# Moving two weight loads ahead of a scatter wait, and five row loads onto ScalarE's queue, in a hybrid mixer and MoE layer

## The chip, the cores and the metric

One core of a Trainium2 chip runs the kernel in one launch. The metric is device microseconds of the whole execution, and lower is better. The kernel before was run three times; one further execution was recorded by the profiler, and all rows below are of that one.

## What is computed

The reference is one trunk layer over 128 context tokens and 512 latent tokens (640 in all, 1024 wide): attention and RWKV-7 heads side by side, an output projection, then a mixture of experts. Only the last part matters here:

```
# hier_moe: x is 640 x 1024, 16 experts with gate/up 1024 x 512 and down 512 x 1024
g_idx   = argmax(x @ router_c + b)                  # 1 of 4 groups
top_i   = top_k(softmax(the group's 4 fine logits), 2)
combine = one_hot(expert_id) * (g_w * top_w)        # two experts for each token
for e in range(16):
    hid = silu(x @ exp_gate[e]) * (x @ exp_up[e])
    out = out + combine[:, e] * (hid @ exp_down[e])
```

All operands are float32, so each of the three matrices of an expert is 2 MB.

## The kernel before, in words

**Tokens by expert.** The kernel doesn't multiply every token by every expert. GpSimd scatters each token's row (4 KB) twice, once for each of its two experts, into a table in HBM (`xg_d`, called gathered_tokens in the profile). It does so in three batches of token tiles: tiles 0 to 2, tile 3, and tile 4 (line 2175; one indirect DMA of 128 rows, 512 KB, for each tile and choice, so two for the last tile). The semaphores `scattered[0..2]` count them home. Which expert comes in which place of the order is computed by VectorE from the counts, and is there when `table_ok` is raised (line 2859, the integer table `plan_i`).

**Rounds.** The MoE is worked off in NR = 12 rounds of 128 rows. A list of quotas (CAPQ, in quarters of 32 rows) says how many rows of each expert fill a round. The first two experts are fixed (FIXED = (1, 0)) and the other fourteen are taken from the table, in the order of their counts. Round 0 holds 64 rows of each fixed expert. Round 1 holds 64 and 32 rows of the fixed experts and 32 of the third expert, the first that is read from the table. Round 2 is the rest of the third expert. So round 1 needs the gate, up and down weights of the third expert (`wg[2]`, `wu[2]`, `wd[2]`), and rows that the last scatter may have written.

**A round on the engines.** TensorE transposes the round's 128 rows (`x_turn`, line 2482), ScalarE copies the transposed rows out of PSUM (`x_out`, line 2244), TensorE multiplies by gate and then up (`products`, line 2488), ScalarE and VectorE form the hidden values (lines 2240, 2968, 2971), TensorE transposes these (`h_turn`, line 2506) and multiplies by down (line 2540). The results are stored by DMAs of ScalarE's queue (line 2268). TensorE's order is written out by hand: x_turn(r + 1) stands behind gate and up of round r, down(r - 1) behind that. x_turn(r) waits for the rows, gate_up(r) for the weights, each with a semaphore of its own.

**Buffers.** Three sets of weights are held. Expert n uses set n % 3 and is loaded when expert n - 3 has been multiplied for the last time (lines 2129 to 2141, in SyncE's queue). Rows of even rounds land in `xg[0]` and of odd rounds in `xg[1]`.

**The order in SyncE's queue ahead of round 1** (lines 2108 to 2128): the fixed experts' weights and round 0's rows; then waits for `h2_ok`, for `table_ok` and for `scattered[2]`; then round 1's rows (`load_rows`, line 1982, three DMAs: 256 KB, 128 KB, and 128 KB whose address is read from the table); then the third expert's gate (line 2125), up (line 2126) and down (line 2127), a constant (line 2128), and the loads for experts 3 and up. SyncE handles its instructions one after the other, so a wait holds all that stands behind it.

**The order in ScalarE's queue** (lines 2288 to 2310): x_out(0), the router's exponentials, h_out(0), then the waits for `table_ok` and `scattered[2]`, round 2's rows (one DMA of 512 KB), x_out(1), round 3's rows (two DMAs of 256 KB), and from there one load_rows(r + 3) in each round.

In the DMA views, q1 is SyncE's queue, q10 is ScalarE's, and q0 carries GpSimd's (software) DMAs.

Of the kernel before, what the change touches and what calls it, by code (L numbers as in the profile page):

```python
# [32 lines left out]
NG, EPG, NE = 4, 4, 16  # L33
# [3 lines left out]
FIXED = (1, 0)  # L37
# [102 lines left out]
def build(nc, x_prompt, x_sample, cache_k, cache_v, state_rwkv, c, c_ctx, w_mod, b_mod, norm1_g, norm2_g, w_in,  # L140
# [4 lines left out]
    with ctx:  # L145
        phase_sems = []

        def sem(name):
            one = nc.alloc_semaphore(name)
            phase_sems.append(one)  # L150
            return one
# [5 lines left out]
        def view(at, *shape):  # L157
            n = int(np.prod(shape))
            assert at + n <= 53000, (at, n)
            v = arena[:, at:at + n]  # L160
            if len(shape) == 1:
                return v
            names = "abcdef"[:len(shape)]
            return v.rearrange("p (%s) -> p %s" % (" ".join(names), " ".join(names)), **dict(zip(names, shape)))
# [121 lines left out]
        def landed(what):  # L286
            return 16 * turn_in_slot[what]
# [1628 lines left out]
        wu = [view(RING + j * PIECE, KT, FE) for j in (2, 3, 6)]  # L1916
        wd = [view(RING + j * PIECE, 4, D) for j in (7, 4, 0)]
        assert CB + HALF + 4 * D <= RING + PIECE and CB + 2 * HALF <= RING + PIECE and RING + 3 * PIECE <= CHM
        assert CHM + 2 * KT * 512 <= RING + 6 * PIECE and CHM + (NCH + 4) * CHUNK + HALF <= RING + 8 * PIECE
        ld_g, ld_u, ld_d = ([sem(f"{n}_{u}") for u in range(3)] for n in ("ld_gate_w", "ld_up_w", "ld_down_w"))  # L1920
# [6 lines left out]
        def up_of(e):  # L1927
            w = exp_up[0, e] if isinstance(e, int) else exp_up[0][bass.ds(e, 1)].squeeze(0)
            return w.rearrange("(p k) n -> p k n", p=P)

        def down_of(e):
            w = exp_down[0, e] if isinstance(e, int) else exp_down[0][bass.ds(e, 1)].squeeze(0)
            return w.rearrange("(p k) n -> p k n", p=P)

        PARTS = 1
        IN_PARTS = {"up": (1,), "down": (0, 1)}

        def in_parts(eng, dst, src, done):
            for i in range(PARTS):
                ks = slice(i * dst.shape[1] // PARTS, (i + 1) * dst.shape[1] // PARTS)  # L1940
                eng.dma_start(dst[:, ks], src[:, ks]).then_inc(done, 16)

        def landed(which, n):
            return 16 * (n // 3 + 1 + (PARTS - 1 if n % 3 in IN_PARTS.get(which, ()) else 0))

        def expert_at(eng, n):
            return eng.value_load(plan_i[0:1, n:n + 1], min_val=0, max_val=NE - 1)
# [28 lines left out]
        def load_rows(eng, r):  # L1976
            for n, c0, q0, nq in SEGS[r]:
                if n < len(FIXED):
                    src = xg_d[FIXED[n] * T + QROWS * q0:FIXED[n] * T + QROWS * (q0 + nq), :]
                else:  # L1980
                    src = xg_d[bass.ds(row_at(eng, n) + QROWS * q0, QROWS * nq), :]
                eng.dma_start(xg[r % 2][QROWS * c0:QROWS * (c0 + nq)], src).then_inc(ld_xg[r % 2], 16)
# [41 lines left out]
        scattered = [sem("scattered_0"), sem("scattered_1")]  # L2024
# [69 lines left out]
        with nc.Block() as block:  # L2094
            @block.sync
            def _(sp):
                load_wout(sp, 1)
                for tt in range(NTT):
                    src_x = x_prompt[0] if tt == 0 else x_sample[0, (tt - 1) * P:tt * P, :]
                    sp.dma_start(xs2[:, tt, :], src_x).then_inc(ld_x5, 16)  # L2100
                for a, i in enumerate((2, 1)):
                    for cc in range(2):
                        sp.dma_start(mod_cols[:, a, cc, :], mod_d[cc, D * i:D * (i + 1)].rearrange("(k p) -> p k", p=P),
                                     allow_slow_non_contiguous=True).then_inc(ld_cols, 16)
                for i, dst, done in ((2, gain2, ld_m2), (1, shift2, ld_m2), (3, gate2, ld_g2b)):
                    for cc in range(2):
                        sp.dma_start(dst[:, cc, :], mod_d[cc, D * i:D * (i + 1)].partition_broadcast(P)).then_inc(done, 16)
                sp.dma_start(wu[0], exp_up[0, FIXED[0]].rearrange("(p k) n -> p k n", p=P)).then_inc(ld_u[0], 16)
                sp.wait_ge(cat_ok, NTT)
                for n in range(2):  # L2110
                    sp.dma_start(wg[n], gate_of(FIXED[n])).then_inc(ld_g[n], 16)
                sp.wait_ge(scattered[0], 96)
                sp.wait_ge(scattered[1], 32)
                load_rows(sp, 0)
                sp.wait_ge(mix_mm, 2 * NTT)
                in_parts(sp, wu[1], up_of(FIXED[1]), ld_u[1])
                sp.wait_ge(attn_read, 1)
                in_parts(sp, wd[0], down_of(FIXED[0]), ld_d[0])
                in_parts(sp, wd[1], down_of(FIXED[1]), ld_d[1])
                sp.wait_ge(h2_ok, NTT)  # L2120
                sp.wait_ge(table_ok, 1)
                sp.wait_ge(scattered[2], 32)
                load_rows(sp, 1)
                e = expert_at(sp, 2)
                sp.dma_start(wg[2], gate_of(e)).then_inc(ld_g[2], 16)
                sp.dma_start(wu[2], up_of(e)).then_inc(ld_u[2], 16)
                sp.dma_start(wd[2], down_of(e)).then_inc(ld_d[2], 16)
                sp.dma_start(iota, consts[:, NCONST + 8 * C:]).then_inc(ld_iota, 16)
                order = sorted((3 * FIRST_ROUND[n] + (0, 1, 5)[k], n, k) for n in range(3, NE) for k in range(3))
                for _, n, k in order:  # L2130
                    r = LAST_ROUND[n - 3]
                    e = expert_at(sp, n)
                    if k == 0:
                        sp.wait_ge(g6_mm, r + 1)
                        sp.dma_start(wg[n % 3], gate_of(e)).then_inc(ld_g[n % 3], 16)
                    elif k == 1:
                        sp.wait_ge(u6_mm, r + 1)
                        sp.dma_start(wu[n % 3], up_of(e)).then_inc(ld_u[n % 3], 16)
                    else:
                        sp.wait_ge(y6_mm, r + 1)  # L2140
                        sp.dma_start(wd[n % 3], down_of(e)).then_inc(ld_d[n % 3], 16)
                def store(tt, half):
                    dst, cols = y_prompt[0] if tt == 0 else y_sample[0, (tt - 1) * P:tt * P, :], slice(512 * half, 512 * half + 512)
                    sp.dma_start(dst[:, cols], yA[tt][:, cols]).then_inc(st7, 16)

                for n, (tt, half) in enumerate(ORDER7):
                    sp.wait_ge(y7, n + 1)
                    store(tt, half)
                sp.wait_ge(over_ok, 1)
                more = n_over(sp)  # L2150
                with sp.If(more > 0):
                    sp.wait_ge(late_mm, 4)
                    sp.wait_ge(st7, 32 * NTT)
                    with sp.Fori(0, NOV) as j:
                        with sp.If(j < more):
                            e = sp.value_load(over_i[0:1, bass.ds(j + 1, 1)], min_val=0, max_val=NE - 1)
                            sp.wait_ge(o_gm, j + 1)
                            sp.dma_start(wg[OSLOT], gate_of(e)).then_inc(o_gate, 16)
                            sp.wait_ge(o_um, j + 1)
                            sp.dma_start(wu[OSLOT], up_of(e)).then_inc(o_up, 16)  # L2160
                            sp.wait_ge(o_ym, j + 1)
                            sp.dma_start(wd[OSLOT], down_of(e)).then_inc(o_down, 16)
                    sp.wait_ge(o_end, 1)
                    for tt, half in ORDER7:
                        store(tt, half)
                    sp.wait_ge(st7, 64 * NTT)
                sp.wait_ge(st7, 32 * NTT)
# [20 lines left out]
            def _(act):  # L2188
# [107 lines left out]
                h_out(0)  # L2296
                act.wait_ge(table_ok, 1)
                act.wait_ge(scattered[2], 32)
                load_rows(act, 2)
                x_out(1)  # L2300
                load_rows(act, 3)
# [36 lines left out]
            def _(pe):  # L2338
# [152 lines left out]
                def weights_landed(r, which):  # L2491
                    landed_ = {"gate": ld_g, "up": ld_u, "down": ld_d}[which]
                    for n, _, q0, _ in SEGS[r]:
                        if q0 == 0:
                            pe.wait_ge(landed_[n % 3], landed(which, n))

                def gate_up(r):
                    pe.wait_ge(xgT_ok, r + 1)
# [61 lines left out]
                for r in range(1, NR):  # L2560
# [6 lines left out]
                        h_turn(r)  # L2567
                    if r in BATCH_IN:
                        oh_turn(BATCH_IN[r])
                pe.wait_ge(ld_d[(NE - 3) % 3], landed("down", NE - 3))  # L2570
                pe.wait_ge(hT6_ok, STORED + 1)
                pe.wait_ge(yo_a, STORED)
                pe.wait_ge(yo_v, STORED)
# [1 line left out]
                h_turn(NR - 1)  # L2575
                late_half(STORED, 1)
                for n in (NE - 2, NE - 1):
                    pe.wait_ge(ld_d[n % 3], landed("down", n))
                pe.wait_ge(hT6_ok, NR)
                late_half(NR - 1, 0)  # L2580
                late_half(NR - 1, 1)
# [484 lines left out]
```

## Time and profile before

| what | us |
|---|---|
| three runs: median (lowest to highest) | 915.35 (911.78 to 916.19) |
| the profiled execution, its own time | 915.25 |
| its span, first to last instruction | 913.4 |
| TensorE busy, share of the span | 845.5, 93% |
| VectorE busy | 430.3, 47% |
| ScalarE busy | 251.6, 28% |
| GpSimd busy | 78.9, 9% |

The profiled execution's time is its span and 1.85 us around it. Lines such as L2488 are the lines of the kernel before. In a timeline or chain, the first column is the start in us from the start of the span, and the second the duration. An engine's name with a q (SPq, ACTq, POOLq) means its instruction queue: what it does to issue DMAs or to read registers. A bracket at the end of a timeline's line gives the idle time ahead of it on that engine and what ended it.

### The profile page before, as it was taken

Reading aid. Unit: us, or ns where it says so; the run is one execution under the profiler, and the core shown is the slowest. Engines: PE = TensorE matmul, PEld = TensorE weight load, DVE = VectorE, ACT = ScalarE, POOL = GpSimd, SP = SyncE. Lnnn points to the kernel's source line nnn. Section 1 sums busy time; section 2 is a strip of 40 time slices with the busy share of each in tenths; the row PEclk is TensorE's granted clock in tenths of the full one; section 3 lists DMA queues with packets and bytes.
Section 4 is the critical chain, followed back from the end, with each engine's and each line's share of the span. In section 5 each row is a group of like instructions: output and inputs, shape, how many; then the busy total and the mean of one; then the engine's idle time right before and its main releaser. Section 6 shows DMA issues by size and latency. Waiting matters only on the chain. (4 is left out here: it accounts for less than half of the span.)

```text
span 913.4 us, 19049 instructions
## 1 busy us (share of the span) xinstructions
PE 845.5 (93%) x8238; PEld 481.6 (53%) x8238; DVE 430.3 (47%) x868; ACT 251.6 (28%) x492; POOL 78.9 (9%) x126
## 2 busy tenths in 40 slices
PE   5999999999989995799989799997999998999997
PEld 3456555544556774788878555432334343433433
DVE  4321466223457886768895657662231000002248
ACT  5002221322588772233331312131111111011110
POOL 1270000000000001122221000310000000000040
PEclk9999999999999997899999899998999999999999
DMA  9999999573990001002321584398999999999993
GB/s 344 327 251 408 376 397 368 204 274 102 334 379 14 14 13 36 4 4 62 96 61 47 176 277 184 141 342 307 383 379 427 384 377 388 425 387 427 393 349 121
DMA packets 72677, 227.91 MB, mean 250 GB/s; under 512 B 10772, under 2 KB 15948, under 8 KB 66192
## 3 DMA queue, kind: packets, MB, share of 16 engines
q1 hardware_dynamic: 61120, 201.38, 59.3%
q10 hardware_dynamic: 7360, 13.59, 4.2%
q0 software_dynamic: 4112, 11.70, 3.8%
q8 instruction: 66, 1.08, 0.5%
q14 instruction: 19, 0.16, 0.1%
HBM read 166.98 MB, written 59.67 MB: 248 GB/s over the span
## 5 line engine op out<-in xcount | busy, mean ns | idle before, releaser
L2488 PE MATMUL ps<-arena 128*32 128x512 f32 (+2 forms) x832 | 172.4, 617 | 8.5 <-DMA arena<-in_exp_up_dram 3.9
L2488 PEld LDWEIGHTS ps<-arena 128*32 128x32 f32 (+2 forms) x832 | 60.1, 136 | 110.5 <-issue 109.0
L1012 PE MATMUL ps<-arena 128*128 128x128 f32 (+1 forms) x384 | 106.8, 435 | 0.0
L1012 PEld LDWEIGHTS ps<-arena 128*128 128x128 f32 x384 | 58.4, 190 | 50.6 <-issue 48.9
L2355 PE MATMUL ps<-arena 128*128 128x512 f32 x160 | 72.1, 596 | 2.0 <-PEq L1516 2.0
L2540 PE MATMUL ps<-arena 128*32 128x512 f32 (+2 forms) x368 | 70.7, 594 | 0.8 <-ACT arena L2258 0.8
L748 DVE SCALAR_TENSOR_TENSOR arena<-arena 128x128 f32<-128x128 f32 (+3 forms) x56 | 31.0, 553 | 70.3 <-ACT arena L655 68.8
L2968 DVE TENSOR_TENSOR arena<-arena,ps 128x512 f32<-128x512 f32 x12 | 8.2, 688 | 94.2 <-ACT arena L2240 94.2
L891 PE MATMUL ps<-arena 128*128 128x512 f32 (+1 forms) x160 | 52.4, 486 | 0.0
L2355 PEld LDWEIGHTS ps<-arena 128*128 128x128 f32 x160 | 29.1, 190 | 33.6 <-issue 33.6
L2540 PEld LDWEIGHTS ps<-arena 128*32 128x32 f32 (+2 forms) x368 | 24.1, 130 | 39.9 <-issue 39.1
L2971 DVE TENSOR_TENSOR arena<-arena,ps 128x512 f32<-128x512 f32 x12 | 8.3, 690 | 71.5 <-PE ps L2488 71.5
L891 PEld LDWEIGHTS ps<-arena 128*128 128x128 f32 x160 | 30.0, 189 | 21.2 <-issue 18.9
L1561 POOL COPY arena<-arena 64x256 f32<-64x256 f32 x40 | 21.2, 529 | 199.8 <-POOLq L1404 106.7
L2244 ACT ACTIVATE arena<-ps 128x1024 f32<-128x1024 f32 x12 | 12.3, 1023 | 89.1 <-PE ps L2482 89.1
L1347 DVE TENSOR_REDUCE arena<-ps 128x1 f32<-128x640 f32 x32 | 24.9, 819 | 16.9 <-PE ps L1104 16.9
L2183 POOL DMA_INDIRECT arena<-expert_outputs,back_i x10 | 9.7, 967 | 263.8 <-DMA expert_outputs<-arena 261.1
L1577 PE MATMUL ps<-arena 64*128 64x128 f32 x320 | 25.6, 306 | 5.9 <-PEq L1404 5.9
L1827 DVE TENSOR_TENSOR arena<-ps,arena 128x1024 f32<-128x1024 f32 x20 | 24.4, 1226 | 12.6 <-PE ps L1577 12.4
L1124 PE MATMUL ps<-arena 128*128 128x128 f32 x160 | 24.8, 287 | 5.7 <-ACT arena L1247 3.7
L2977 DVE COPY arena<-ps 128x512 f32<-128x512 f32 x10 | 6.9, 692 | 47.8 <-PE ps L2540 47.8
L1238 ACT ACTIVATE arena<-ps,arena 128x640 f32<-128x640 f32 x32 | 25.7, 804 | 7.9 <-DVE arena L1347 7.9
(402 smaller groups left out, 1311.7 us busy)
## 6 DMA issues: line engine op xcount, KB each, us to landing
gathered_tokens<-arena SPq DMA_DIRECT2D x16, 2560.0 KB, 21.2
arena<-in_exp_up_dram SPq DMA_DIRECT2D x16, 2048.0 KB, 24.4
arena<-in_exp_gate_dram SPq DMA_DIRECT2D x16, 2048.0 KB, 21.8
arena<-in_exp_down_dram SPq DMA_DIRECT2D x16, 2048.0 KB, 22.7
arena<-in_w_mod_dram SPq DMA_DIRECT2D x12, 2048.0 KB, 15.8
arena<-in_w_in_dram SPq DMA_DIRECT2D x4, 2048.0 KB, 14.0
arena<-in_x_sample_dram SPq DMA_DIRECT2D x8, 512.0 KB, 8.9
expert_outputs<-arena ACTq DMA_DIRECT2D x8, 512.0 KB, 11.7
```

What stands on the lines that cost most here:

```text
L748: ins = dve.scalar_tensor_tensor(o[:, a:b], r_[:, base + off:base + off + b - a], mu[0:m, k, e:e + 1], o[:, a:b], ALU.mult, ALU.add)
L891: mm = pe.matmul(ps[:, b + half, 0:w], hT[:, k, tt * P:(tt + 1) * P], ring_of(("qkv", half))[:, k, 0:w], start=(k == 0), stop=(k == KT - 1))
L1012: mm = pe.matmul(ps[:, b, 0:hi - lo], ring_of(what)[:, k, (e % 4) * P:(e % 4) * P + P], hT[:, k, lo:hi], start=(k == 0), stop=(k == KT - 1))
L1124: mm = pe.transpose(ps[:, 4 + y // 4, (y % 4) * P:(y % 4 + 1) * P], prob[:, g, y * P:(y + 1) * P], ident)
L1238: act.activation(prob[:, g], score_banks(g), ACT.Exp, bias=negmax[:, n:n + 1], accum_out=rsum[:, n:n + 1]).then_inc(exp_ok, 1)
L1347: dve.tensor_reduce(negmax[:, n:n + 1], score_banks(g), AX.X, ALU.max, negate=True).then_inc(max_ok, 1)
L1561: pool.tensor_copy(rows(u, 1 - w)[:, w, jh::2], heads[:, jh::2]).then_inc(ld_v[s % 2], 1)
L1577: mm = pe.matmul(ps[:, 2 * z + p, j * P:(j + 1) * P], both(rows(chm, p), z, s, j, B_), both(rows(chm, p), z, s, j, A_), start=True, stop=True)
L1827: dve.tensor_tensor(G[s % 2][:, z].rearrange("q (i y) n -> q i (y n)", y=2), ps[:, 2 * z:2 * z + 2, :].rearrange("q b (x n) -> q (b x) n", ...
L2355: mm = pe.matmul(ps[:, b, :], catT[k4][:, j, tt * P:(tt + 1) * P], wout[:, half, NC4 * k4 + j, :], start=(k4 == 0 and j == 0), stop=(k4 == ...
L2488: mm = pe.matmul(ps[c:c + m, b, :], xgT[:, k, c:c + m], w[n % 3][:, k, :], start=(k == 0), stop=(k == KT - 1))
L2540: mm = pe.matmul(ps[c:c + m, Y0 + half, :], hidT[:, k, c:c + m], wd[n % 3][:, k, half * 512:(half + 1) * 512], start=(k == 0), stop=(k == 3))
```

## The change

It does four things. SyncE issues the third expert's gate and up loads as soon as `table_ok` is raised, and waits for `scattered[2]` only behind them, ahead of the down load. Round 1's rows are no longer loaded by SyncE. ScalarE loads them, behind its own wait for `scattered[2]` and ahead of round 2's rows. And a helper that could split a weight load in parts, with PARTS = 1, is removed: the loads that it issued are issued directly, each as one DMA, as it did, and `landed` gives the same numbers as before.

```diff
-        PARTS = 1
-        IN_PARTS = {"up": (1,), "down": (0, 1)}
-
-        def in_parts(eng, dst, src, done):
-            for i in range(PARTS):
-                ks = slice(i * dst.shape[1] // PARTS, (i + 1) * dst.shape[1] // PARTS)
-                eng.dma_start(dst[:, ks], src[:, ks]).then_inc(done, 16)
-
-        def landed(which, n):
-            return 16 * (n // 3 + 1 + (PARTS - 1 if n % 3 in IN_PARTS.get(which, ()) else 0))
+        def landed(n):
+            return 16 * (n // 3 + 1)
...
                 sp.wait_ge(mix_mm, 2 * NTT)
-                in_parts(sp, wu[1], up_of(FIXED[1]), ld_u[1])
+                sp.dma_start(wu[1], up_of(FIXED[1])).then_inc(ld_u[1], 16)
                 sp.wait_ge(attn_read, 1)
-                in_parts(sp, wd[0], down_of(FIXED[0]), ld_d[0])
-                in_parts(sp, wd[1], down_of(FIXED[1]), ld_d[1])
+                for n in range(2):
+                    sp.dma_start(wd[n], down_of(FIXED[n])).then_inc(ld_d[n], 16)
                 sp.wait_ge(h2_ok, NTT)
                 sp.wait_ge(table_ok, 1)
-                sp.wait_ge(scattered[2], 32)
-                load_rows(sp, 1)
                 e = expert_at(sp, 2)
                 sp.dma_start(wg[2], gate_of(e)).then_inc(ld_g[2], 16)
                 sp.dma_start(wu[2], up_of(e)).then_inc(ld_u[2], 16)
+                sp.wait_ge(scattered[2], 32)
                 sp.dma_start(wd[2], down_of(e)).then_inc(ld_d[2], 16)
                 sp.dma_start(iota, consts[:, NCONST + 8 * C:]).then_inc(ld_iota, 16)
...
                 act.wait_ge(table_ok, 1)
                 act.wait_ge(scattered[2], 32)
+                load_rows(act, 1)
                 load_rows(act, 2)
                 x_out(1)
                 load_rows(act, 3)
...
-                            pe.wait_ge(landed_[n % 3], landed(which, n))
+                            pe.wait_ge(landed_[n % 3], landed(n))
```

## Rows read from the trace of the kernel before

**Rows 1.** The page, first line.
```profile
span 913.4 us, 19049 instructions
```

**Rows 2.** The chain of waits that ended last: start, us, what.
```profile
610.67 0.96 POOL gathered_tokens L2175
...
611.94 9.29 DMA gathered_tokens<-arena,slot_i
...
624.55 9.71 DMA arena<-in_exp_gate_dram
...
735.94 40.19 DMA arena<-in_exp_up_dram
```

**Rows 3.** Timeline of TensorE, parts from 621 to 830 us.
```profile
621.48 7.09 PE L2540 MATMUL ps<-arena 128*64 128x512 f32 x32 [0.78 <-ACT arena L2258]
629.66 1.16 PE L2482 MATMUL ps<-arena 128*128 128x128 f32 x8 [1.10 <-DMA arena<-gathered_tokens]
634.39 16.75 PE L2488 MATMUL ps<-arena 128*32 128x512 f32 x128 [3.57 <-DMA arena<-in_exp_gate_dram]
...
765.31 7.07 PE L2488 MATMUL ps<-arena 128*32 128x512 f32 x64
776.26 8.77 PE L2488 MATMUL ps<-arena 128*32 128x512 f32 x64 [3.88 <-DMA arena<-in_exp_up_dram]
...
816.05 13.94 PE L2488 MATMUL ps<-arena 128*32 128x512 f32 x128
```

**Rows 4.** Windows of 1 us on TensorE: busy, granted clock, DMA share, GB/s.
```profile
633.00:634.00 1.00, 0.00 (x0) 0.64 1.07 459
634.00:635.00 1.00, 0.61 (x4) 0.50 1.00 426
...
640.00:641.00 1.00, 1.00 (x12) 0.95 1.06 328
```

**Rows 5.** Timelines of VectorE, SyncE's queue and ScalarE, one after the other.
```profile
613.22 0.18 DVE L2859 CAST plan_i<-arena 128x32 int32<-128x32 f32 x1
...
556.79 0.81 SPq L2111 DMA_DIRECT2D arena<-in_exp_gate_dram  x2
...
621.30 2.46 SPq L1982 DMA_DIRECT2D arena<-gathered_tokens  x3
...
644.48 1.45 SPq L2135 DMA_DIRECT2D arena<-in_exp_gate_dram  x2
...
630.86 1.02 ACT L2244 ACTIVATE arena<-ps 128x1024 f32<-128x1024 f32 x1 [9.52 <-PE ps L2482]
```

**Rows 6.** Queues (packets, MB, share) in 612:614, 615.5:616, 616:622, 655:665.
```profile
q1 hardware_dynamic: 54, 0.85, 103.1%
...
q1 hardware_dynamic: 6, 0.10, 74.8%
q0 software_dynamic: 10, 0.04, 19.8%
...
q0 software_dynamic: 273, 0.99, 40.2%
q1 hardware_dynamic: 32, 0.26, 11.2%
...
q1 hardware_dynamic: 246, 3.51, 82.9%
q10 hardware_dynamic: 196, 0.73, 18.4%
```

**Rows 7.** Landings: L2175 in 580:593; L1982 in 630:640; L2111; L2135 in 640:650.
```profile
DMA to landing us min/median/max: 3.3/3.6/4.2
...
DMA to landing us min/median/max: 9.2/10.9/12.5
...
DMA to landing us min/median/max: 8.7/11.0/13.2
...
DMA to landing us min/median/max: 9.2/11.3/13.5
```

More of the change, by code:

```diff
@@ L2569, in _ @@
                         oh_turn(BATCH_IN[r])
-                pe.wait_ge(ld_d[(NE - 3) % 3], landed("down", NE - 3))
+                pe.wait_ge(ld_d[(NE - 3) % 3], landed(NE - 3))
                 pe.wait_ge(hT6_ok, STORED + 1)
@@ L2577, in _ @@
                 for n in (NE - 2, NE - 1):
-                    pe.wait_ge(ld_d[n % 3], landed("down", n))
+                    pe.wait_ge(ld_d[n % 3], landed(n))
                 pe.wait_ge(hT6_ok, NR)
```

## The prediction

> **What bounds the kernel now.** I read the chain of waits first, because it tells which wait sets the end. From 624.55 us on it runs: third expert's gate load, round 1's products, then TensorE from round to round, then one up load of 40.19 us issued at 735.94 [rows 2], and TensorE again to the tail. The tail (last results stored, gathered, summed) hangs on TensorE's last down products, so what moves TensorE moves the end.
>
> The timeline of TensorE shows how little is to be had. After down(0), which ends at 628.57, it waits 1.10 us for round 1's rows, transposes them, and waits 3.57 us for the third expert's gate weights; much later it waits 3.88 us for an up load [rows 3]. Nothing else of note stops it in the MoE.
>
> Why are rows and gate late? The last two scatters are started at 610.67 and 611.94, and the second lands 9.29 us later, at 621.23 [rows 2]. The first seven scatters, on idle queues, landed in 3.3 to 4.2 us [rows 7]. The table had been there since 613.40 (613.22 + 0.18) [rows 5]; SyncE got past its wait for the scatters, issued three row DMAs in 2.46 us from 621.30 [rows 5], and the gate load at 624.55, which took 9.71 us [rows 2].
>
> The decisive view is that of the DMA queues. From 612 to 614 the 16 DMA engines serve only q1 (54 packets in 2 us, 16 KB each, weights issued earlier); no scatter packet is served, though both scatters have been issued. From 615.5 q0 and q1 take turns, 10 packets to 6 in half a microsecond. From 616 to 622 q1 has only 32 packets left, and q0 finishes its remaining 273 [rows 6]. So the scatters landed at 621.23 because q1 ran dry. The change removes that.
>
> **The change part by part.**
>
> *Gate and up issued early.* Behind the table SyncE reads one register; between the last row DMA's end (621.30 + 2.46 = 623.76) [rows 5] and the gate issue (624.55) [rows 2] that took 0.8 us. So gate is issued at 613.40 + 0.8 = 614.2 instead of 624.55, up half a microsecond later. q1 is then still draining, so its 4 MB (256 packets of 16 KB) follow without a gap. They drain together with the scatters (next part) and so are there by about 631, before round 1 can use them: before, gate landed at 634.26 (624.55 + 9.71) [rows 2].
>
> *What they are moved past: POOL's scatters.* At 616 q0 has 273 packets to go [rows 6], and q1 now has 32 + 256 = 288. How fast does a queue of 4 KB packets move beside full weight traffic? From 655 to 665 q10 moved 196 packets beside 246 of q1 [rows 6]: 19.6 a microsecond. 273 / 19.6 = 13.9 us, so the scatters land at 616 + 14 = 630, not 621.23. Bounds: 621.23, if they weren't slowed at all; and 633, if all bytes of both queues must pass first, 0.26 + 4.2 + 0.99 MB [rows 6], at the 328 GB/s of the window from 640, in which rows and weights also mixed [rows 4]: 16.6 us. I take 630, the rate of the nearest row.
>
> *Rows of round 1 moved to ScalarE.* ScalarE has nothing to do ahead of x_out(1) (it idled 9.52 us [rows 5]), so the three issues cost its engine nothing; they are the same 2.5 us of issuing as in SyncE's queue [rows 5], and start at the scatters' landing as before. Before, rows were complete at 629.6 (x_turn(1) starts at 629.66 [rows 3]), 8.3 us after the issue of the first. Now the down load (2 MB), which was issued after them, goes out ahead of them in the other queue, and shares the engines with them. Beside full weight traffic ScalarE's row DMAs issued between 630 and 640 took 9.2 to 12.5 us [rows 7]. So the rows take between 8.3 us (no slower) and about 12.5 us; down's 2 MB will have passed before that and I take 10. Rows at 630 + 10 = 640. Round 2's rows go out 3 us after, and aren't needed before round 1's products are done. Down isn't needed until after round 2's products. Both are hidden.
>
> *Round 1's start.* Before, x_turn(1) took 1.16 us from 629.66 [rows 3], and ScalarE's copy 1.02 from 630.86 [rows 5]: products could have begun at 632.0, that is 2.3 after the rows, and began at 634.39 only because of gate. Now gate is there, but TensorE has idled since 628.57, 11.5 us. Before, with one transposition between 628.57 and 634.39, the granted clock was down to 0.50 (1.2 of 2.4 GHz) when products began, and was back at 0.95 in the window from 640 [rows 4]. It will be at 0.50 during the transposition too: 0.85 us more. Products begin at 640 + 2.3 + 0.85 = 643.2. Against 634.39 that is **8.8 us later**. The clock's cost within the products stays: 16.75 us where the same 128 matmuls took 13.94 at the full clock [rows 3], 2.8 us, paid before and after.
>
> *What the later wait gives back.* The up load that TensorE waited 3.88 us for [rows 3] came late because q1 was never empty after 644.48: each load stood behind others, 40.19 us by then [rows 2]. Those loads are released by TensorE, so they move by the same 8.8 us, and only the backlog at 644.48 is new: before, the down load was still arriving; after, q1 is empty. That is worth little: the two gate loads from 644.48 landed in 9.2 and 13.5 us [rows 7] (the second was issued about 1.1 later [rows 5], so 14.6 from the first), and the two fixed experts' gates, on an empty queue, in 8.7 and 13.2 [rows 7] (the second at most 0.4 later [rows 5], 13.6 from the first). So 1.0 us comes back. If the wait vanished with its half clock (8.77 for 7.07 us [rows 3]), it would be 3.88 + 1.70 = 5.6: the upper bound.
>
> *The helper's removal* changes no instruction: PARTS is 1.
>
> *Sum:* 8.8 - 1.0 = +7.8 us. The profiled execution's own time is 915.25 (span 913.4 [rows 1]), 0.1 under the median of 915.35. 915.25 + 7.8 = **923.0 us**, slower by 0.85%. About 0.5% (4.6 us) is what a measurement of this kernel can tell from no change.
>
> **The rivals.**
>
> *A, the forecast:* the scatters and weights take turns, products of round 1 begin 4 to 14 us later. For it: half-microsecond turns at 615.5, and the steady 196 to 246 at 655 [rows 6]. Against it: the rate is that of q10, and q0 has been seen beside q1 for one microsecond only.
>
> *B, the scatters are done in few long turns.* The turns need not be of one packet: rows that sum all 16 engines can't show it. q0 has some 17 (273 / 16) packets left for each engine. If an engine gave q0 all of them in one turn, it would wait for one turn of q1: anything from 0 to 10 us (some 17 pieces, at 54 packets / 16 engines / 2 us = 1.7 a microsecond [rows 6]) and then finish. The last engine decides, but with 2 packets left of the old load the turn is likely early: landing at about 625. Rows 9 later, 634; products at 637; +2.4, less 1.0: 916.7 us, no change. This is also the case in which the slowing is real but half what I take.
>
> The Trainium skill, page "DMA: Bandwidth & Descriptors", section "Queues, rings and completion order", has such a rule: an engine goes round the queues but drains a whole packet, typically 9 to 17 descriptors, before it switches. With turns of 9 it would give my 630, with 17 this rival. The trace has no row by engine that decides.
>
> *C, faster.* q0 holds its own, the scatters land at 621.3 as before, and the row DMAs, issued at once by ScalarE, stay at 8.3 us. Then the rows are there at 629.6 and products begin at 632.0, as gate is already there: 2.4 us less, and with a pause of 3.4 instead of 5.8 us the clock may hold, 2.8 us more; the later wait gives 1.0 to 5.6. Together 6.2 to 10.8: 904 to 909 us. It decides on one point: whether scatters or rows slow down beside 4 MB of weights. For it, the 3.57 us wait for gate is real and is removed. Against it, no scatter packet was served from 612 to 614 [rows 6], and every row load beside weights took 9 us or more [rows 7].
>
> *D, the change doesn't do what it says:* SyncE might not reach the gate issue at 614, if something ahead of it in the queue still held it. All that stands ahead is issued to fill the queue that is full at 612 [rows 6], and h2_ok is raised by VectorE ahead of the table. I give it nothing of its own.
>
> **How the numbers follow.** A has 0.72, B 0.16, C 0.10; 0.02 is left for a time over 930. The range of A: scatters at 628, rows 8.3 later at full clock, gives products at 638.6, +4.2, less 1.0 to 5.6, so 914 to 918.5 at the low end; scatters at 633, rows 12.5 later, products at 648.6, gives +14.2 and 929.5 at the high end, with nothing given back. The range of 8 in 10 takes in A and most of B: 911 to 929.5. Slower by over 0.5% (above 919.9): nearly all of A, 0.71. Within 0.5%: B and A's low end, 0.19. Faster: 0.10.
>
> **What the profile of the changed kernel would show.** Right: gate issued near 614.2; the two L2175 DMAs of the last batch land 17 us or more after their issue; q0 and q1 both have packets in each window from 616 to 630; the down load is issued near 630; TensorE's wait ahead of L2482 grows from 1.10 to about 11 us and is put down to gathered_tokens; no wait for in_exp_gate_dram; clock 0.50 at the start of round 1's products; the L2488 wait for in_exp_up_dram near 3 us. Wrong: scatters that land by 625, or rows by 632; then it is B or C.

## The result and the profile after

The changed kernel takes 923.11 us (median of four runs; 918.59 to 927.05), the kernel before 913.57 (median of four, the three told of above and one more; 909.61 to 916.19). The ratio is 1.0095, interval 1.0060 to 1.0129: slower by about 9 us. The profiled execution took 924.19 us, with a span of 922.4 where before had 913.4 [rows 1]. Of these 9.0 us, 0.84 lie ahead of the MoE: down(0) starts at 622.32 instead of 621.48 [rows 3], in code that the change doesn't touch. The start of down(0) moved by several us from one execution to the next in all that follows, so I measure from it.

The chain of waits of the changed kernel, around round 1 (start, us, what):

```profile
612.79 15.58 DMA gathered_tokens<-arena,slot_i
...
630.54 11.43 DMA arena<-gathered_tokens
...
642.01 1.99 PE ps L2474 x8
...
644.02 1.03 ACT arena L2235
```

The second scatter of the last batch needs 15.58 us where it needed 9.29 [rows 2]; the first, issued at 611.52, is hardly slower than before (9.1 us for 8.6). The row load behind it is new on the chain: the last of the three takes 11.43 us. Gate has left the chain.

TensorE's timeline:

```profile
622.32 7.09 PE L2532 MATMUL ps<-arena 128*64 128x512 f32 x32 [0.78 <-ACT arena L2249]
642.01 1.97 PE L2474 MATMUL ps<-arena 128*128 128x128 f32 x8 [12.60 <-DMA arena<-gathered_tokens]
645.10 15.54 PE L2480 MATMUL ps<-arena 128*32 128x512 f32 x128 [1.11 <-ACT arena L2235]
...
784.53 8.77 PE L2480 MATMUL ps<-arena 128*32 128x512 f32 x64 [2.64 <-DMA arena<-in_exp_up_dram]
```

Against the kernel before [rows 3]: the wait for rows grew from 1.10 to 12.60 us, the 3.57 us for gate are gone, and the late wait for an up load shrank from 3.88 to 2.64. Round 1's products begin 22.8 us after down(0)'s start (645.10 - 622.32), before 12.9 (634.39 - 621.48).

SyncE's queue and the value that releases it:

```profile
614.07 0.18 DVE L2851 CAST plan_i<-arena 128x32 int32<-128x32 f32 x1
...
615.67 0.35 SPq L2115 DMA_DIRECT2D arena<-in_exp_gate_dram  x1
...
628.39 0.33 SPq L2118 DMA_DIRECT2D arena<-in_exp_down_dram  x1
...
653.98 1.45 SPq L2126 DMA_DIRECT2D arena<-in_exp_gate_dram  x2
```

The change does what it says: gate is issued 1.4 us after the table. The queues (packets, MB, share) from 618 to 619 and from 620 to 628, then, with rows in q10, from 633 to 636:

```profile
q0 software_dynamic: 92, 0.34, 83.0%
q1 hardware_dynamic: 8, 0.07, 15.5%
...
q1 hardware_dynamic: 213, 3.21, 93.7%
q0 software_dynamic: 81, 0.26, 8.1%
...
q1 hardware_dynamic: 46, 0.75, 79.8%
q10 hardware_dynamic: 48, 0.19, 20.4%
```

For a moment around 618 the weights' queue had almost nothing (gate's first packets were not there yet) and the scatters ran at 92 packets a microsecond. Then gate and up came, and the last 81 packets took 8 us. Before, no such tail stood beside weights. The third pair shows the rows and down taking turns, 48 packets to 46. But the rows were issued at 628.45, and in the 3.4 us after that no packet of theirs was served. This is q1 alone from 628.4 to 631.8, then both queues from 631.8 to 633:

```profile
q1 hardware_dynamic: 93, 1.26, 100.8%
...
q1 hardware_dynamic: 27, 0.44, 89.6%
q10 hardware_dynamic: 8, 0.03, 6.7%
```

The experiments come back to this.

TensorE's clock, windows of 1 us (busy, granted clock, DMA share, GB/s):

```profile
634.00:635.00 1.00, 0.00 (x0) 0.85 1.00 311
635.00:636.00 1.00, 0.00 (x0) 0.50 0.90 287
...
648.00:649.00 1.00, 1.00 (x12) 0.82 0.56 205
649.00:650.00 1.00, 1.00 (x16) 1.00 0.00 0
```

After some 5 us without work the granted clock is 0.50 (1.2 GHz). It came back 3.3 us after the products began (0.82 as the mean of the window from 648), before only after 5.7 (0.95 in the window from 640 [rows 4], products from 634.39), so round 1's products cost 15.54 us and not 16.75.

### The profile page after: what moved, and what is told of

It is laid out like the page before. It is cut to its first block and busy times, and to the rows that moved or that the text cites. A ratio compares the mean times of both kernels' runs of the same rounds, so it can differ in the third digit from the quotient of the medians.

```text
span 922.4 us, 19049 instructions
## 1 busy us (share of the span) xinstructions
PE 845.6 (92%) x8238; PEld 481.0 (52%) x8238; DVE 430.3 (47%) x868; ACT 251.8 (27%) x492; POOL 79.4 (9%) x126
## 5 line engine op out<-in xcount | busy, mean ns | idle before, releaser
L891 PEld LDWEIGHTS ps<-arena 128*128 128x128 f32 x160 | 30.0, 189 | 21.2 <-issue 18.7
## 6 DMA issues: line engine op xcount, KB each, us to landing
arena<-in_w_in_dram SPq DMA_DIRECT2D x4, 2048.0 KB, 12.9
```

What stands on the lines that cost most here:

```text
L891: mm = pe.matmul(ps[:, b + half, 0:w], hT[:, k, tt * P:(tt + 1) * P], ring_of(("qkv", half))[:, k, 0:w], start=(k == 0), stop=(k == KT - 1))
```

## The experiments

Each is told by three lengths besides its time: from the start of the last scatter to its landing, from there to round 1's rows (the end of TensorE's wait for them), and from down(0)'s start to round 1's products. The last column is the start of the products that waited for the late up load, from down(0)'s start. All lengths are of one profiled execution each and good to 0.1 us; ratios are to the kernel before on the same chip.

| run | scatter | rows | products | late up | ratio (interval) |
|---|---|---|---|---|---|
| before | 9.3 | 8.4 | 12.9 | 154.8 | |
| changed | 15.6 | 13.6 | 22.8 | 162.2 | 1.0095 (1.0060 to 1.0129) |
| rows moved only | 9.7 | 9.9 | 12.4 | 154.9 | 0.9996 (0.9969 to 1.0022) |
| the same again | 9.2 | 10.1 | 12.1 | 153.5 | 1.0000 (0.9980 to 1.0020) |
| weights early only | 15.4 | 9.4 | 18.4 | 158.3 | 1.0080 (1.0054 to 1.0107) |
| down behind rows | 15.8 | 5.8 | 15.1 | 154.8 | 1.0027 (1.0007 to 1.0047) |
| gate only early | 14.3 | 16.1 | 24.0 | 165.4 | 1.0108 (1.0072 to 1.0143) |
| down in ScalarE's queue | 16.3 | 7.4 | 16.2 | 156.3 | 1.0016 (0.9994 to 1.0037) |
| gate half way | 9.6 | 16.2 | 19.4 | 159.3 | 1.0050 (1.0023 to 1.0076) |
| round 2's rows later | 16.3 | 13.0 | 22.8 | 163.7 | one time, 923.09 us |
| constant behind rows | 16.0 | 12.9 | 22.5 | 161.8 | one time, 916.71 us |
| expert read ahead | 10.0 | 15.3 | 18.8 | 158.5 | 1.0018 (0.9993 to 1.0043) |
| the same again | 9.8 | 15.4 | 18.7 | 158.5 | 1.0065 (1.0039 to 1.0090) |
| half of gate early | 12.1 | 14.6 | 20.3 | 160.0 | 1.0046 (1.0025 to 1.0067) |

All diffs are against the changed kernel.

### The two halves of the change

Rows moved only (gate and up wait for the scatters again):

```diff
+                sp.wait_ge(scattered[2], 32)
                 e = expert_at(sp, 2)
                 sp.dma_start(wg[2], gate_of(e)).then_inc(ld_g[2], 16)
                 sp.dma_start(wu[2], up_of(e)).then_inc(ld_u[2], 16)
-                sp.wait_ge(scattered[2], 32)
```

> Only the rows of round 1 are moved to ScalarE's queue; gate and up stay behind the scatters. Theory (weights ahead of the scatters delay these): the second scatter of the last batch lands about 9.3 us after its start, as before. SyncE then issues gate some 2.5 us earlier than before (no row issues ahead of it), so gate lands near 632 instead of 634.3, rows land 8 to 10 us after the scatters, and round 1's products begin between 632 and 634: the time is 0 to 4 us under before. Rival (ScalarE's queue is what slows the rows): rows land 13 us after the scatters as in the changed kernel, products begin near 638, 4 us over before.

Weights early only:

```diff
                 sp.wait_ge(scattered[2], 32)
+                load_rows(sp, 1)
                 sp.dma_start(wd[2], down_of(e)).then_inc(ld_d[2], 16)
...
-                load_rows(act, 1)
                 load_rows(act, 2)
```

> Only gate and up are issued early; round 1's rows stay in SyncE's queue behind the scatter wait, ahead of down. Theory: scatters land near 628, 15 us after the start of the second, as in the changed kernel; the rows then need 8 to 9 us, because nothing but round 2's rows runs beside them once gate and up have drained: products begin near 640, some 5 us later than before, time 3 to 5 us over before. Rival (moving the rows is the cost, the delay of the scatters none): the time is that of before or under it by 3.

Measured: the early weights delay the last scatter to 15.4 us and make the kernel slower by 0.8% by themselves; moving the rows alone leaves the scatter at 9.7 and the time at 0.9996. Both theories held against their rivals in their lengths. But two things are new. The expected gain of the moved rows didn't come, though products began 0.5 us earlier; TensorE's late wait had grown instead:

```profile
631.74 15.52 PE L2480 MATMUL ps<-arena 128*32 128x512 f32 x128 [1.11 <-ACT arena L2235]
...
774.26 9.07 PE L2480 MATMUL ps<-arena 128*32 128x512 f32 x64 [5.76 <-DMA arena<-in_exp_up_dram]
```

5.76 us where before waited 3.88 [rows 3]. And the early weights' measured +0.8% (7.3 us, 4.9 to 9.8) is more than the 3 to 5 us that I expected and more than the 3.5 us by which the late up load moved in the profiled execution. In that execution another 3.0 us lie ahead of down(0) (624.45 for 621.48), in code that the change doesn't touch; whether that is chance or the change isn't shown.

### What slows the rows

Down behind rows (down and the small constant are issued when the rows have landed):

```diff
-                sp.wait_ge(scattered[2], 32)
+                sp.wait_ge(ld_xg[1], rows_landed(1))
                 sp.dma_start(wd[2], down_of(e)).then_inc(ld_d[2], 16)
```

> The changed kernel, but the third expert's down load and the small constant are issued only when round 1's rows have landed. Theory (the 13.5 us from the scatters' landing to that of the rows is sharing with down's 2 MB): 8 to 9.5 us instead, products begin 4 to 5 us earlier than in the changed kernel, time 918 to 920. Rival (the row loads themselves, on ScalarE's queue beside round 2's, take that long): 12 to 13.5 us, time as in the changed kernel.

```profile
630.40 1.85 PE L2474 MATMUL ps<-arena 128*128 128x128 f32 x8 [5.01 <-DMA arena<-gathered_tokens]
```

The rows now land 5.8 us after the scatters (630.4 - 624.6) instead of 13.6: 7.8 us, more than I expected, and the time falls to 1.0027. The scatter is as late as in the changed kernel, 15.8. Part of the 7.8 us is the start: the rows were issued at 624.64 and their first packets came 1.3 us later and not 3.4, though q1 was still serving the up load. From 625.9 to 626.6:

```profile
q10 hardware_dynamic: 19, 0.08, 35.5%
q1 hardware_dynamic: 11, 0.08, 29.5%
```

Round 2's rows later:

```diff
                 load_rows(act, 1)
+                x_out(1)
                 load_rows(act, 2)
-                x_out(1)
```

> The changed kernel with round 2's rows (512 KB) loaded behind x_out(1) instead of right behind round 1's. Theory (it is the other queue's weight packets that slow round 1's rows, since round 2's stand behind them in one queue): rows land 12 to 13.5 us after the scatters, against 13.6 in the changed kernel. Rival (round 2's rows compete): 8 to 10 us.

Constant behind rows:

```diff
                 sp.dma_start(wd[2], down_of(e)).then_inc(ld_d[2], 16)
+                sp.wait_ge(ld_xg[1], rows_landed(1))
                 sp.dma_start(iota, consts[:, NCONST + 8 * C:]).then_inc(ld_iota, 16)
```

> The changed kernel with the small constant (64 KB in pieces of 512 bytes) issued when round 1's rows have landed; down stays ahead of the rows. If the many small packets are what slows the rows: rows land 9 to 10 us after the scatters. If down's 2 MB are: 12 to 13 us. I expect the second, with about 1 us for the constant.

13.0 and 12.9 us, against 13.6: 512 KB behind the rows in their own queue, and 64 KB of small pieces beside them, are worth 0.6 and 0.7 us. So of the 7.8 us, about 7 are down's 2 MB, issued when it is: in the same moment as the rows and in the other queue. (The second kernel's 916.71 us is one execution whose part ahead of down(0) was 6 us shorter than in the changed kernel's; its lengths from there are those of the changed kernel.)

### How much beside the scatters

Gate only early:

```diff
                 sp.dma_start(wg[2], gate_of(e)).then_inc(ld_g[2], 16)
-                sp.dma_start(wu[2], up_of(e)).then_inc(ld_u[2], 16)
                 sp.wait_ge(scattered[2], 32)
+                sp.dma_start(wu[2], up_of(e)).then_inc(ld_u[2], 16)
```

> The changed kernel with gate alone issued early, up behind the scatter wait. Theory (the scatters finish when the weight traffic beside them has passed): with 2 MB instead of 4 beside them the second lands 5 us earlier, 10 to 11 us after its start instead of 15.6; up and down then run beside the rows, which take 12 to 13.5 us; products begin 3 to 5 us earlier than in the changed kernel, time 918 to 920. Rival (any load issued before the scatters land costs them the same): 15 us after its start, time as in the changed kernel.

My expectation fell. With half the traffic the scatter still took 14.3 us. The queues from 616 to 622 of this run:

```profile
q1 hardware_dynamic: 134, 2.03, 79.0%
q0 software_dynamic: 140, 0.50, 20.5%
```

134 weight packets and 140 scatter packets, one for one (some ten of each are tiny ones, as the bytes show), until gate's 2 MB were nearly through. From 616 on the scatters had 161 packets left, and one weight matrix has 128 of 16 KB. So one matrix is enough to make them wait almost to their last packet; the second added only 1.1 to 2.0 us (15.4 to 16.3 for 14.3). And the 2 MB taken away there came back beside the rows: up and down, 4 MB, 16.1 us. By its median this was the slowest kernel of all, 1.0108, but its interval doesn't tell it from the changed kernel.

Gate half way (a semaphore of its own for each of the last two scatters; gate is issued when the first has landed, up and down when the second has):

```diff
...
                 e = expert_at(sp, 2)
+                sp.wait_ge(scattered[2], 16)
                 sp.dma_start(wg[2], gate_of(e)).then_inc(ld_g[2], 16)
+                sp.wait_ge(scattered[3], 16)
                 sp.dma_start(wu[2], up_of(e)).then_inc(ld_u[2], 16)
-                sp.wait_ge(scattered[2], 32)
...
```

> The changed kernel, but gate is issued when the first of the last two scatters has landed, and up and down when the second has. Theory: gate's first packets come 2 us after its issue, when the second scatter is done or almost, so that lands 9 to 11 us after its start; the rows then share with gate, up and down, and take 12 to 16 us, as they did with up and down beside them (16.1): products begin 11 to 13 us after down(0)'s end, time 918 to 921. Rival (the early gate is the whole cost of the change): products begin 6 us after down(0)'s end, time as before.

9.6 and 16.2 us: the scatter is free, the rows pay. The ratio is 1.0050, about half that of the changed kernel.

Down issued ahead of the scatters' landing wasn't tried: its buffer covers token rows that the scatters still read.

### One queue or two

Down in ScalarE's queue, right behind the rows:

```diff
-                sp.wait_ge(scattered[2], 32)
-                sp.dma_start(wd[2], down_of(e)).then_inc(ld_d[2], 16)
+                sp.wait_ge(ld_xg[1], rows_landed(1))
                 sp.dma_start(iota, consts[:, NCONST + 8 * C:]).then_inc(ld_iota, 16)
...
                 load_rows(act, 1)
+                act.dma_start(wd[2], down_of(expert_at(act, 2))).then_inc(ld_d[2], 16)
                 load_rows(act, 2)
```

> The changed kernel, but down is issued by ScalarE, in the same queue as round 1's rows and right behind them, and the constant behind the rows' landing. Theory (rows are slow because another queue's packets take every other turn): in one queue the rows are ahead of down, so they land 6 to 7 us after the scatters, as with down held back (5.8), but down lands without a hole. Products begin 8 us after down(0)'s end as there, and the up load that TensorE waits for late comes earlier by the hole closed, up to 4 us: time 911 to 915, equal to before or under it by up to 0.3%. Rival (down's bytes cost the rows wherever they are issued): rows 10 to 13 us after the scatters, time 919 to 923.

The rows land in 7.4 us with the same 2 MB issued right behind them, and the time is 1.0016; I expected that of before or up to 0.3% under, and the interval takes in that of before. So down's bytes need not slow the rows: behind them in their own queue they hardly do. But two things changed at once. Down also went out 4.35 us after the first row load, where in the changed kernel it went out 0.06 us ahead of it:

```profile
627.27 3.64 ACTq L1974 DMA_DIRECT2D arena<-gathered_tokens  x3
631.62 1.46 ACTq L2290 DMA_DIRECT2D arena<-in_exp_down_dram  x1
```

Which of the two helps, the queue or the later issue, this run doesn't show. The next pair tests the issue by itself, with the weights in the other queue. (Down(0) ran at the lower clock in this execution, 8.78 us, which lengthens its last two columns by 1.7.)

### A head start of a microsecond

Expert read ahead: rows in ScalarE's queue, weights behind the scatter wait, but the register is read ahead of it, so gate goes out 0.1 us after the first row load and not 1.0.

```diff
                 e = expert_at(sp, 2)
+                sp.wait_ge(scattered[2], 32)
                 sp.dma_start(wg[2], gate_of(e)).then_inc(ld_g[2], 16)
                 sp.dma_start(wu[2], up_of(e)).then_inc(ld_u[2], 16)
-                sp.wait_ge(scattered[2], 32)
```

> Gate and up stay behind the scatter wait, as in the run with only the rows moved, but the third expert's number is read from the table ahead of the wait. What bounds the kernel now, by the runs so far: where products of round 1 are early (before, and rows moved alone), the late up load lands 147.7 to 147.9 us after the end of down(0) whatever they do, because SyncE's weight queue never empties; so only an earlier start of that queue counts. Here gate goes out about 0.1 us after the scatters' landing instead of 1.0: the up load lands 0.8 us earlier relative to down(0), and the time is 0.5 to 1.5 us under before, at the edge of what can be told. Rival (the bound is round 1's products): no change against the rows moved alone, or worse, as the rows now share with gate sooner.

I expected a small gain. The late up load came 3.6 us later than with the rows moved only, not 0.8 earlier, because the rows took 15.3 us and not 9.9; the time, 1.0018, can't be told from before.

Half of gate early (the first half of gate ahead of the scatter wait, the second behind it, down in ScalarE's queue, the constant behind the rows; the wait for this gate counts both halves):

```diff
-                sp.dma_start(wg[2], gate_of(e)).then_inc(ld_g[2], 16)
+                sp.dma_start(wg[2][:, 0:4], gate_of(e)[:, 0:4]).then_inc(ld_g[2], 16)
+                sp.wait_ge(scattered[2], 32)
+                sp.dma_start(wg[2][:, 4:8], gate_of(e)[:, 4:8]).then_inc(ld_g[2], 16)
                 sp.dma_start(wu[2], up_of(e)).then_inc(ld_u[2], 16)
-                sp.wait_ge(scattered[2], 32)
-                sp.dma_start(wd[2], down_of(e)).then_inc(ld_d[2], 16)
+                sp.wait_ge(ld_xg[1], rows_landed(1))
...
                 load_rows(act, 1)
+                act.dma_start(wd[2], down_of(expert_at(act, 2))).then_inc(ld_d[2], 16)
                 load_rows(act, 2)
...
```

> Half of gate (1 MB) is issued early, the other half and up at the scatters' landing, down in ScalarE's queue behind round 1's rows, the constant behind the rows' landing. Theory: 1 MB beside the scatters delays them by 1.5 to 3 us (whole gate: 5), and the weight queue starts 2 us fuller; rows land 8 to 11 us after the scatters, products begin 7 to 9 us after down(0)'s end, the late up load lands 146 to 147.5 us after it: time 2 us under before to 1 over. Rival (any early weights cost the scatters the full 5 us): products begin 11 us after down(0)'s end, 3 to 5 us over before.

Half a matrix costs the scatters 2.8 us, as expected. It isn't half the packets, though, but packets of half the size: 8 KB each, so 128 again. From 614 to 618:

```profile
q1 hardware_dynamic: 141, 1.04, 61.5%
q0 software_dynamic: 153, 0.53, 32.4%
```

So there are as many weight packets to wait for as with a whole matrix, each with half the bytes. The rows, again issued at the same moment as weights, took 14.6 us, which wasn't expected, and the time came out 0.46% over before. (Down went out in the rows' own queue here, 3.6 us behind the first of them; that alone didn't help.) A difference of 0.9 us in one issue, worth 5 us: I ran the pair again, side by side.

> The same code as the run with only the rows moved, on one chip with the next one, to settle whether a head start of 0.9 us for the rows is worth some 5 us of their landing. If it is: rows land 9 to 11 us after the scatters, products begin 5 to 6 us after down(0)'s end, time that of before within 2 us. If the first profile was chance: 13 us or more.

> The same code as the run with the expert read ahead, on one chip with the one before it. If the head start counts: rows land 14 to 16 us after the scatters, products begin 11 to 12 us after down(0)'s end, time 2 to 4 us over the run beside it. If not: rows as in the run beside it, 9 to 11 us, and the same time.

It held: 10.1 against 15.4 us for the rows, 1.0000 against 1.0065 for the time. The difference in time is 5.4 us (918.50 and 913.09), more than the 2 to 4 that I expected; the first pair, run on two chips, can't be told apart by time (0.9996 and 1.0018). And in the rows-moved run products began 3.3 us after down(0)'s end, not 5 to 6: down(0) itself ran at the lower clock (8.78 us) and the products at the full one. ScalarE's and SyncE's queues in the two:

```profile
621.64 3.54 ACTq L1974 DMA_DIRECT2D arena<-gathered_tokens  x4
...
622.61 0.35 SPq L2116 DMA_DIRECT2D arena<-in_exp_gate_dram  x1
```

```profile
623.68 3.53 ACTq L1974 DMA_DIRECT2D arena<-gathered_tokens  x4
...
623.78 0.35 SPq L2116 DMA_DIRECT2D arena<-in_exp_gate_dram  x1
```

And the DMA queues. With the head start, from 622.5 to 624.5 (the first packets of either):

```profile
q10 hardware_dynamic: 113, 0.39, 87.2%
q1 hardware_dynamic: 2, 0.03, 5.9%
```

Without it, from 624.5 to 626.5, and from 626.5 to 630.5:

```profile
q1 hardware_dynamic: 26, 0.43, 100.4%
...
q1 hardware_dynamic: 67, 1.10, 79.1%
q10 hardware_dynamic: 48, 0.20, 16.1%
```

With the engines to themselves for two microseconds the rows pass 113 packets. Without, they pass none in the same time, though they were issued 0.1 us before the weights, and then 12 a microsecond.

The same split runs through all twelve runs with round 1's rows in ScalarE's queue. In the four in which SyncE issued no weight load within 0.9 us of the first row load (the two with the rows moved only, down behind rows, down in ScalarE's queue), the rows' first packet came 1.3 us after that issue. In the eight in which it issued one within 0.1 us (the changed kernel among them), it came 3.0 to 4.6 us after. In two of the first four (down behind rows, down in ScalarE's queue) q1 was still serving earlier weights, so it isn't a busy queue beside the rows that holds their first packet, but a weight load issued with them. What in the issue does it isn't shown.

## Why the prediction was right

The forecast was 923.0 us, slower by 0.85%; measured are 923.11 and 0.95%. The mechanism is the one forecast, and the experiments show it against its rivals. The closeness is in part luck. The forecast was +7.8 us on a base of 915.25; the kernel before came out at 913.57 and the difference at about 9. And within the sum three terms were mis-sized, by -2.5, +3.6 and -1.2 us, and nearly cancelled.

- **Gate issued at 614.2, q1 without a gap.** It was issued 1.4 us after the table and not 0.8. The gap that I had excluded was there, around 618, and the scatters used it. So the second scatter took 15.58 us and not 18 (to 630), and the first only 9.1, where I had said 17 or more for both. The step was mis-sized, by 2.5 us. The rate at which q0 moves beside weights, put at 19.6 packets a microsecond from another queue's row, measured 23 in the gate-only kernel (140 in 6 us); in the changed kernel it wasn't even: 92 in the gap's one microsecond, and 81 in the last 8.
- **Rows in 10 us.** They took 13.6. Here too the step was mis-sized, by 3.6 us the other way: I took a value between 8.3 (no slower) and 12.5 (full weight traffic), and down's 2 MB, issued with the rows, are worth 7 us. The term had no part for what the later runs show to decide: which queue's packets are served first (here 3.4 us passed before the first of the rows').
- **Products 8.8 us later.** 9.9 later, from down(0)'s start (22.8 less 12.9). The transposition took 1.97 us for 1.16: the 0.85 us at half clock are right.
- **The products' own clock cost unchanged.** It shrank by 1.2 us (15.54 for 16.75).
- **1.0 us given back at the late wait.** 1.24 (2.64 for 3.88), and its half clock stayed (8.77 both times), as I took it. The runs bear the reason out too. In those where SyncE's queue was empty when expert 3's gate was issued, the products that wait for the late up load begin 130.4 to 131.4 us after that issue (changed kernel: 784.53 - 653.98 = 130.55); with a backlog it is 131.8 before (776.26 - 644.48), and 133.7 and 134.1 in the two runs with the rows moved only.
- **Sum:** 9.9 - 1.2 - 1.2 = 7.5, with 0.84 ahead of the MoE and 0.7 in the tail, 9.0 of span.

Rival B, long turns: its sign, scatters landed by 625, didn't come (628.37), and that they landed ahead of 630 is owed to the gap around 618. Packet counts of 46 to 48 and 134 to 140 fit turns of one packet, or of equal numbers on both sides. The Trainium skill, page "DMA: Bandwidth & Descriptors", section "Queues, rings and completion order", has an engine drain a packet of some 9 to 17 descriptors before it goes to the next queue. Counts summed over 16 engines can't refute that, but nothing here needs it.

Rival C, faster: its condition failed, as the scatters and the rows both slowed down. But its price was wrong too, and no step of mine said why. It summed 2.4 us of earlier products, 2.8 of clock, and the late wait. The rows-moved run done again had most of that: products 0.8 us earlier (though down(0), at the lower clock, took 8.78 us for 7.09) and at the full clock (13.94 us for the 128 matmuls), 3.6 us of C's 5.2, and its time was 1.0000. Its late wait was this:

```profile
775.36 9.14 PE L2480 MATMUL ps<-arena 128*32 128x512 f32 x64 [5.52 <-DMA arena<-in_exp_up_dram]
```

The weight stream bounds: with products at 12.1, 12.4, 12.9 or 15.1 us, the late products begin at 153.5 to 154.9. So up to 15 us, earlier or later products of round 1 cost or gain next to nothing, and beyond that they cost nearly in full (16.2 us gives 156.3, 22.8 gives 162.2). That also explains why holding down back almost heals the changed kernel with products still 2.2 us later than before. Whether another order of the weight loads would lower the stream's floor is open; the one that I tried for it (expert read ahead) ran into the rows.

None of the kernels beat the one before.

## What to carry to other kernels

A load issued early is not free because its engine is idle: it takes every other packet from the small transfer in another queue that someone is waiting for. Count packets, not bytes: one matrix with about as many packets as that transfer has left held it nearly to the end, and the second cost little more. Put what must land first in the same queue and well ahead of the bulk, or give it a head start (1 us was worth 5 here); don't issue both at once from two engines. And before counting a gain at one wait, look for the next wait down the line that is fed by a transfer stream: it takes back what you gain, and forgives a loss only up to its own slack.

## What the runs showed of the hardware

- Two queues of different packet sizes share by packets, not bytes, as far as sums over 16 engines show: in the gate-only kernel 140 scatter packets (mostly 4 KB, 0.50 MB) went beside 134 weight packets (mostly 16 KB, 2.03 MB) in 6 us, and in the changed kernel 48 row packets beside 46. The small-packet queue gets a fifth of the bytes.
- When a row load and a weight load start from two queues within 0.1 us, the weight load's packets came first for at least 2 us (26 packets to none), and the rows took 15.4 us; with 0.9 us of head start, 10.1. Over the twelve runs with round 1's rows in ScalarE's queue the first row packet came 1.3 us after its issue without a weight load issued beside it, and 3.0 to 4.6 us after with one. I hadn't expected an order of issue so small to count so much, nor the queue that issued second to be served first. Why it is first wasn't tried.
- After 5 us without matmuls the granted clock was 0.50; it came back 3.3 us after the products began in the changed kernel and 5.7 us after in the kernel before. The same code with the rows moved only ran round 1's products in 15.52 us in one execution, with a stretch at the lower clock, and in 13.94 in the other, at the full one.
